# Softmax probabilities scaled before they are turned, and P·V made with the channels on partitions, in an eight-core hybrid encoder layer

**Profile.** One profiled execution on the slowest core, in us unless ns is written; L12 is line 12 of the kernel. 1 busy time (PEld: TensorE's weight loads), 2 busy tenths in 40 slices (PEclk: granted clock), 3 DMA queues, 4 the chain that ended last, 5 costly groups with the idle time before them and its releaser, 6 DMA issues.

```text
span 596.2 us, 8717 instructions; the slowest of 8 cores (589.0 to 596.2 us)
## 1 busy us (share of the span) xinstructions
PE 570.6 (96%) x2774; PEld 469.2 (79%) x2774; DVE 461.3 (77%) x635; ACT 348.6 (58%) x434; POOL 88.5 (15%) x99
## 2 busy tenths in 40 slices
PE   5989999999999999999999999999998799999996
PEld 2679888888888888888888888887777577888884
DVE  3987999869766776656688787778899897889792
ACT  3654445584927454542736654686597766776861
POOL 2000100753320120400400500050051000000000
PEclk9889999999999999999999999999999999999999
DMA  8952015663313112141337647446599999999950
GB/s 231 308 198 98 10 37 177 69 181 24 84 15 57 37 37 71 36 71 37 96 96 198 187 142 201 150 128 218 155 312 342 342 329 336 342 341 345 341 201 35
DMA packets 22158, 98.57 MB, mean 165 GB/s; under 512 B 2466, under 2 KB 2786, under 8 KB 16354
## 3 DMA queue, kind: packets, MB, share of 16 engines
q1 hardware_dynamic: 19730, 93.79, 48.1%
q10 hardware_dynamic: 2384, 4.23, 6.5%
HBM read 97.45 MB, written 0.56 MB: 164 GB/s over the span
## 4 chain that ended last, share of the span: by engine, by line
PE 79%; DVE 10%; issue 5%; DMA 3%; ACT 2%; DVEq 0%; SPq 0%; ACTq 0%
PE ps L1395 13%; PE ps L1397 13%; PE ps L1396 13%; PE ps L1403 8%; PE ps L1406 8%; PE ps L1404 8%; PE ps L1505 3%; DMA wraw<-wp 2%; PE ps L1519 2%; DVE llo L1267 2%; PE ps L1652 2%; PE ps L1521 2%; DVE xr L938 1%; DVE h_all L946 1%; PE ps L1538 1%
## 5 line engine op out<-in xcount | busy, mean ns | idle before, releaser
L1395 PE MATMUL ps<-h_all,whi 128*128 128x512 f32 (+1 forms) x336 | 134.8, 401 | 2.5 <-DVE wlo L960 1.3
L1397 PE MATMUL ps<-h_all,wlo 128*128 128x512 f32 (+1 forms) x336 | 131.3, 391 | 0.0
L1396 PE MATMUL ps<-h_all,whi 128*128 128x512 f32 (+1 forms) x336 | 131.1, 390 | 0.0
L1267 DVE TENSOR_TENSOR llo<-lraw,lhi 128x2048 fp32r<-128x2048 f32 x45 | 102.8, 2331 | 8.9 <-ACT lhi L809 8.7
L979 DVE SCALAR_TENSOR_TENSOR cacc<-praw,cols_sb,cacc 128x1024 f32<-128x1024 f32 x76 | 100.9, 1327 | 9.5 <-ACT cacc L602 1.7
L960 DVE TENSOR_TENSOR wlo<-wraw,whi 128x1024 fp32r<-128x1024 f32 x76 | 94.9, 1288 | 13.8 <-ACT whi L543 13.6
L543 ACT CAST whi<-wraw 128x1024 fp32r<-128x1024 f32 x76 | 77.9, 1048 | 20.2 <-DMA wraw<-wp 19.9
L809 ACT CAST lhi<-lraw 128x2048 fp32r<-128x2048 f32 x45 | 84.1, 1910 | 5.7 <-DMA lraw<-wp 3.9
L1395 PEld LDWEIGHTS ps<-h_all,whi 128*128 128x128 f32 x336 | 64.1, 191 | 17.4 <-issue 5.6
L574 ACT COPY praw<-ps 128x512 f32<-128x512 f32 x40 | 23.4, 584 | 87.3 <-PE ps L1397 87.3
L1397 PEld LDWEIGHTS ps<-h_all,wlo 128*128 128x128 f32 x336 | 63.9, 190 | 12.9
(11 more groups left out here) (259 smaller groups left out, 966.4 us busy)
## 6 DMA issues: line engine op xcount, KB each, us to landing
lraw<-wp SPq DMA_DIRECT2D x45, 1024.0 KB, 11.6
wraw<-wp SPq DMA_DIRECT2D x76, 512.0 KB, 6.1
seg<-cum_d ACTq DMA_DIRECT2D x16, 256.0 KB, 6.9
xr<-xt SPq DMA_DIRECT2D x4, 640.0 KB, 12.8
xr<-xt SPq DMA_DIRECT2D x4, 384.0 KB, 6.9
post<-post SPq DMA_DIRECT2D x2, 512.0 KB, 12.4
x_res<-x_own SPq DMA_DIRECT2D x1, 512.0 KB, 16.1
out<-result SPq DMA_DIRECT2D x2, 256.0 KB, 2.1
```

Of the source, the lines that this page charges most:

```text
L1267: ve.tensor_tensor(llo[m % RAW2][:], lraw[m % RAW2][:], lhi[m % RING2][:].bitcast(F32), ALU.subtract).then_inc(S("l_lo_done"), 1)
L1395: te.matmul(dst, wh[:, w], cols_(h_hi, k), start=k == 0, stop=False, skip_group_check=True)
L1396: te.matmul(dst, wh[:, w], cols_(h_lo, k), start=False, stop=False, skip_group_check=True)
L1397: ins = te.matmul(dst, wl[:, w], cols_(h_hi, k), start=False, stop=k == KT - 1, skip_group_check=True)
```

**Timings so far.**

| what | value |
|---|---|
| median of the timed runs | 593.7 us |
| the profiled execution's own time | 598.12 us |
| span of its slowest core | 596.2 us |
| spans of the eight cores | 589.0 to 596.2 us |
| PE busy | 570.6 us (96%) |
| DVE busy | 461.3 us (77%) |
| ACT busy | 348.6 us (58%) |
| granted clock of TensorE, windows from 165 to 335 us | 1.00 |
| PE waits in the window 165 to 335 us | 0.2 us |
| ACT copy of a PSUM bank, `praw<-ps` 128x512 | 584 ns |
| the chain that ended last: PE | 79% of the span |

**Reference program.**

```python
scores = jnp.einsum('bnqkrd,bnskd->bnkrqs', qb, kwin).astype(jnp.float32) * (Dh ** -0.5)
...
scores = jnp.where(valid[:, None, None][None], scores + bias[None], -jnp.inf)
sink_l = sink.astype(jnp.float32).reshape(KV, R)[None, None, :, :, None]
m = jnp.maximum(jnp.max(scores, axis=-1), sink_l)
p = jnp.exp(scores - m[..., None])
denom = jnp.sum(p, axis=-1) + jnp.exp(sink_l - m)
out = jnp.einsum('bnkrqs,bnskd->bnqkrd', p, vwin.astype(jnp.float32))
out = out / jnp.moveaxis(denom, -1, 2)[..., None]
return out.reshape(Bsz, L, H * Dh).astype(q.dtype)
...
y_attn = windowed_gqa(q, k, v, attn_sink[i]) @ w_attn_proj[i]
```

**Modification.**

- ScalarE multiplies the probabilities by 1/denominator before they are turned: 16 activations of 128x384 (`scale_probs`), in `END` of steps 4, 6, 8 and 10. The reciprocal moves on VectorE to a place ahead of the last tap of those steps' convolution.
- The first two heads of each unit are turned in a new slot `PRE`, behind the second half of the tile, and no longer in `MID`; the other two stay in `END`.
- In steps 5, 7, 9 and 11 ScalarE does the silu of the step before ahead of the move of the new tile's first half.
- P·V has v (64 columns of weights) stationary and two heads' turned probabilities (256 columns) moving; even heads go to array columns 0 to 63, odd heads to columns 64 to 127. Three key blocks and two halves make 6 matmuls a unit; before there were 12.
- The result has the channels on partitions. `turn_o`, `attn_out` and `o_sb` go away; ScalarE and VectorE split each unit's result into `o_hi` and `o_lo` right after its P·V, and the PSUM bank 2 is held until `o_lo` is written, where it was held until `attn_out`.

```diff
--- before.py
+++ after.py
@@ -92,6 +92,7 @@
 
 
 MID = [[] for _ in range(STEPS)]
+PRE = [[] for _ in range(STEPS)]
 END = [[] for _ in range(STEPS)]
 END[1] += [("q", 0)]
 END[2] += [("q", 1)]
@@ -102,8 +103,8 @@
 for _u in range(UNITS):
     for _j in range(2):
         (MID, END)[_j][4 + 2 * _u] += [("score", _u, _j)]
-        (MID, END)[_j][5 + 2 * _u] += [("turn_p", _u, _j)]
-MID[13] += [("turn_o",)]
+        (PRE, END)[_j][5 + 2 * _u] += [("turn_p", _u, _j)]
+SCALE_P = {4 + 2 * _u: _u for _u in range(UNITS)}
 POST = [[] for _ in range(STEPS)]
 _own = [("zg", _j, _k) for _j in range(4) for _k in range(KT)] + [("attn", _k) for _k in range(KT)]
 for _i, _n in ((13, 4), (14, 4), (15, 8), (16, 4), (17, 4), (18, 8), (19, 8)):
@@ -237,7 +238,6 @@
     sq = [[at(f"sq0{j}", [P, QK, 3 * CHUNK], r2 + 3 * j * K) for j in range(XQ)],
           [at(f"sq1{j}", [P, QK, 5 * CHUNK], r2 + off * K) for j, off in enumerate((12, 17, 0, 5))]]
     y = at("y", [P, INNER], r2)
-    o_sb = at("o_sb", [P, KT, 2, HEAD], r2 + 8 * K)
     seg = at("seg", [P, 2, QR, CHUNK], r2 + 12 * K)
     dt_tri = at("dt_tri", [P, 4, CHUNK], r2 + 16 * K)
     h_sb = at("h_sb", [P, 2, 4 * HEAD], r2 + 18 * K)
@@ -710,9 +710,14 @@
                 sc.activation(junk_y[:, 0:c1 - c0], y[:, c0:c1], ACT.Square, accum_out=stat[:, part:part + 1]
                               ).then_inc(S("y_squared"), 1)
 
-            def o_high():
-                act.wait_ge(S("o_turned"), 1)
-                sc.copy(o_hi[:].rearrange("p (a t) l -> p a (t l)", a=2), ps[:, 6:8, :]).then_inc(S("o_hi_done"), 1)
+            def scale_probs(a):
+                act.wait_ge(S("denominators"), a + 1)
+                for r in range(QR):
+                    sc.activation(prob[:, r, :], prob[:, r, :], ACT.Copy, scale=soft[:, a % 2, 4, r:r + 1]).then_inc(S("p_scaled"), 1)
+
+            def o_high(u):
+                act.wait_ge(S("pv_done"), u + 1)
+                sc.copy(o_hi[:, 2 * u:2 * u + 2, :], tiles_4(ps[:, 2, 256:512])).then_inc(S("o_hi_done"), 1)
 
             def fill(tags):
                 for tag in tags:
@@ -722,8 +727,8 @@
                         exps(tag[1])
                     elif tag[0] == "turn_p":
                         prob_moves(tag[1], tag[2])
-                    elif tag[0] == "turn_o":
-                        o_high()
+                    elif tag[0] == "pv":
+                        o_high(tag[1])
 
 
             for u in range(XQ):
@@ -767,6 +772,8 @@
 
             for i in range(1, STEPS):
                 q = pair_y(i)
+                if i - 1 in SCALE_P:
+                    tile_silu(i - 1)
                 tile_move(i, 0)
                 hi(PIECE["tile", i] + LEAD)
                 if q is not None:
@@ -775,7 +782,7 @@
                     dt_sums()
                 if i == TURN_Q:
                     q_turned()
-                if i != SUM_DT + 1:
+                if i != SUM_DT + 1 and i - 1 not in SCALE_P:
                     tile_silu(i - 1)
                 fill(MID[i])
                 if pair_prep(i) is not None:
@@ -785,6 +792,7 @@
                 if i == STEPS - 1:
                     middle_tap_part(0)
                 tile_move(i, 1)
+                fill(PRE[i])
                 if i < STEPS - 1:
                     middle_tap(i)
                 else:
@@ -793,6 +801,8 @@
                 if i == SUM_DT:
                     seg_load(0)
                 fill(END[i])
+                if i in SCALE_P:
+                    scale_probs(SCALE_P[i])
                 own_moves(POST[i][:3] if i == STEPS - 1 else POST[i])
 
             def root_table():
@@ -976,6 +986,8 @@
                 dve.wait_ge(S("tap_done"), i + 1)
                 dve.wait_ge(S("halo_done"), 4 * (i + 1))
                 for j in (0, 1, 3, 4):
+                    if j == 4 and i in SCALE_P:
+                        denominators(SCALE_P[i])
                     ins = ve.scalar_tensor_tensor(dst[:], src[:, :, j:j + CHUNK], w(j), dst[:], ALU.mult, ALU.add)
                     if j < TAPS - 1:
                         link(ins)
@@ -1171,30 +1183,19 @@
                 p = a % 2
                 dve.wait_ge(S("exp_done"), (a + 1) * (QR + 1))
                 link(ve.tensor_tensor(soft[:, p, 3, :], soft[:, p, 3, :], soft[:, p, 5, :], ALU.add))
-                link(ve.reciprocal(soft[:, p, 4, :], soft[:, p, 3, :]))
-
-            def attn_out(a):
-                t = 2 * a
-                dve.wait_ge(S("pv_done"), a + 1)
-                ve.tensor_tensor(o_sb[:, t:t + 2, :, :].rearrange("p t u e -> p (t u) e"),
-                                 ps[:, 2, 256:512].rearrange("p (r e) -> p r e", e=HEAD),
-                                 per_head(soft[:, a % 2, 4, :], HEAD), ALU.mult).then_inc(S("o_done"), 1)
-
-            def o_low():
-                dve.wait_ge(S("o_hi_done"), 1)
-                ve.tensor_tensor(o_lo[:].rearrange("p (a t) l -> p a (t l)", a=2), ps[:, 6:8, :],
-                                 o_hi[:].rearrange("p (a t) l -> p a (t l)", a=2).bitcast(F32), ALU.subtract).then_inc(S("o_lo_done"), 1)
+                ve.reciprocal(soft[:, p, 4, :], soft[:, p, 3, :]).then_inc(S("denominators"), 1)
+
+            def o_low(u):
+                dve.wait_ge(S("o_hi_done"), u + 1)
+                ve.tensor_tensor(o_lo[:, 2 * u:2 * u + 2, :], tiles_4(ps[:, 2, 256:512]), o_hi[:, 2 * u:2 * u + 2, :].bitcast(F32),
+                                 ALU.subtract).then_inc(S("o_lo_done"), 1)
 
             def fill(tags):
                 for tag in tags:
                     if tag[0] == "score":
                         biased(tag[1], tag[2])
-                    elif tag[0] == "turn_o":
-                        o_low()
-                    elif tag[0] == "turn_p" and tag[2] == 0:
-                        denominators(tag[1])
                     elif tag[0] == "pv":
-                        attn_out(tag[1])
+                        o_low(tag[1])
 
             dve.wait_ge(S("const_step"), 6)
             ve.scalar_tensor_tensor(dist[:], dist[:], -1.0, dist[:], ALU.mult, ALU.min).then_inc(S("dist_negated"), 1)
@@ -1634,7 +1635,7 @@
 
             def turn_p(a, half):
                 for r in (2 * half, 2 * half + 1):
-                    pe.wait_ge(S("exp_done"), a * (QR + 1) + r + 1)
+                    pe.wait_ge(S("p_scaled"), a * QR + r + 1)
                     bank = 7 - r % 2
                     take(bank)
                     for kb in range(3):
@@ -1645,14 +1646,15 @@
             def pv(a):
                 pe.wait_ge(S("pt_moved"), (a + 1) * QR)
                 take(2)
-                for r in range(QR):
-                    kv = head_at(a, r)[1]
-                    for kb in range(3):
-                        c = 256 + r * HEAD
-                        ins = te.matmul(ps[:, 2, c:c + HEAD], prob_t[:, r, kb * CHUNK:(kb + 1) * CHUNK],
-                                        v_sb[:, kb, kv * HEAD:(kv + 1) * HEAD], start=kb == 0, stop=kb == 2, skip_group_check=True)
+                for kb in range(3):
+                    for u in range(2):
+                        kv = head_at(a, u)[1]
+                        keys = slice(kb * CHUNK, (kb + 1) * CHUNK)
+                        ins = te.matmul(tiles_4(ps[u * HEAD:(u + 1) * HEAD, 2, 256:512]), v_sb[:, kb, kv * HEAD:(kv + 1) * HEAD],
+                                        prob_t[:].rearrange("p (r u) c -> p r u c", u=2)[:, :, u, keys], start=kb == 0, stop=kb == 2,
+                                        skip_group_check=True)
                 ins.then_inc(S("pv_done"), 1)
-                held[2] = ("o_done", a + 1)
+                held[2] = ("o_lo_done", a + 1)
 
             def own_rows(items):
                 for item in items:
@@ -1660,6 +1662,8 @@
                     if k == 0:
                         take(6)
                         take(7)
+                        if item[0] == "attn":
+                            pe.wait_ge(S("o_lo_done"), UNITS)
                     ready(n)
                     if item[0] == "zg":
                         a_hi, a_lo = h_hi[:, k, own(CHUNK)], h_lo[:, k, own(CHUNK)]
@@ -1670,20 +1674,9 @@
                     by_tokens([(ps[:, 6 + b, :], two_banks[b]) for b in range(2)], a_hi, a_lo, whi[n % RING1], wlo[n % RAW1],
                               k == 0, k == KT - 1).then_inc(S("piece_done"), 1)
 
-            def turn_o():
-
-                pe.wait_ge(S("o_done"), KV)
-                take(6)
-                take(7)
-                o_rows = o_sb[:].rearrange("p t u e -> p t (u e)")
-                for t in range(KT):
-                    ins = te.transpose(ps[:, 6 + t // 4, (t % 4) * P:(t % 4 + 1) * P], o_rows[:, t, :], ident[:])
-                ins.then_inc(S("o_turned"), 1)
-                held[6] = held[7] = ("o_lo_done", 1)
-
             def fill(tags):
                 for tag in tags:
-                    {"turn_o": turn_o, "q": q_rows, "score": score, "turn_p": turn_p, "pv": pv}[tag[0]](*tag[1:])
```

(1 more changed line is left out.)

**Effect.** New time over old: 1.0438, so slower.

The changed kernel takes 619.7 us (median), the kernel before 593.4 us: a ratio of 1.0438, 95% interval 1.0414 to 1.0463. It is 26.3 us slower. The profiled execution after is a typical one (619.83 us); the one before was 598.12 us, some 4 us above its own median, so the two spans differ by less. In some executions two or four cores ran at a lower granted clock than the others for much of the attention steps and took up to 10% longer; the numbers here leave those executions out, and of the version without the scalings, where every execution had such cores (median 625.3 us), they leave out those cores alone.

A forecast was written before the change was run, and what follows sets the result against it. The prediction took TensorE to bound the steps the change touches. From 593.7 us it added 20 us of waits and subtracted 5 us of gain, 609 us, then took 607 us for overlap, range 598 to 613.

The forecast's parts named there:

- TensorE bounds these steps: Steps the change touches: TensorE waited 0.2 us from 165 to 335 us, at full clock, so any new wait is loss.
- The gain of P·V and of the transposes, 5 us: TensorE: P·V falls from 2.7 to 1.7 us a unit, 4 us over four units; eight dropped transposes give some 0.8 us.
- The waits, 20 us: TensorE in steps 5, 6, 7, 9 and 11: waits made by ScalarE's new order sum to 20 us.
- for h in steps 9 and 11: ScalarE moves h only after scalings, silu, tile move and weight cast: TensorE waits 4.4 us in each step.
- for the bank that P·V holds in step 6: Bank 2 stays held until the result is split, behind h's move and the silu: about 4.0 us before y_parts.
- for the turns in step 5: Second pair of turns needs banks ScalarE empties late, behind silu, move, cast and decay exponentials: about 5.5 us.
- in step 7: Second pair of turns needs banks ScalarE empties late, behind silu, move and cast: about 1.8 us.
- the sum itself: Whole kernel: 593.7 us plus 20 us of waits minus 5 us of gain makes 609 us.
- The shading from 609 down to 607 us: Whole kernel: some of the estimates will overlap, so 607 us is taken instead of the net 609.
- The strongest way to the other side: Column halves overlap fully (gain 6.5 us), ScalarE catches up, only two h waits of 3 us stay: about 593 us.

**Why the prediction was right in its direction and wrong in its size.**

The main cause: TensorE, which bounds the steps with the attention work, waits seven times (22.5 us in all) for ScalarE, whose new order puts the silu and other work ahead of what TensorE needs next; and behind the four waits of over 4 us it runs at half its clock for 4 to 6 us, another 10.8 us. The new P·V and the transposes that went away give back 5.9 us. 593.4 + 22.5 + 10.8 - 5.9 is 620.8 us; measured were 619.7 us, 26.3 us above the kernel before (ratio 1.0438, interval 1.0414 to 1.0463). The prediction said 607 us, 598 to 613. Of the 12.7 us between, the clock behind the waits is the main term; the waits were also 2.5 us longer than summed.

- TensorE bounds these steps, so every wait is a loss: right. It waited 0.7 us there before.
- The gain of P·V and of the transposes, 5 us: right, a little small. The prediction took the overlap of column halves from that of the scores' row halves, 0.65 of the serial time; it was 1.45 us of 2.6 (twelve records at 216 ns, an estimate), 0.56. With this P·V alone, its probabilities unscaled and ScalarE's order as before but for the split of the result, the kernel took 587.45 us, 5.8 us less than before. The Trainium skill, "TensorE: Matmul & The Clock Gate", section on packing small matmuls, says that matmuls with few output channels run at the same time when their outputs lie in different column groups; the trace agrees (1.45 us against the 2.6 us in series).
- The waits, 20 us: right in place and nearly in size. Forecast and measured: for h in steps 9 and 11, 4.4 and 5.1 us each; for the bank that P·V holds in step 6, 4.0 and 4.2 us; for the turns in step 5, 5.5 and 5.9 us (0.6 of it for the silu), in step 7, 1.8 and 2.1 us. With the move of h put back ahead of the silu, the two waits for h fell to 2.7 us (613.0 us); with the split of the result ahead of the move of h as well, that of step 6 went (607.8 us); with the moves of turned probabilities ahead of the decay exponentials too, that of step 5 fell from 5.3 to 1.1 us. All three together, with the 16 scalings in place, took 602.4 us, 17.3 of the 26.3 us back. So the loss comes mostly from where ScalarE's work stands, not from how much of it there is.
- The step that failed is the sum itself: it priced a wait at its own length. TensorE pays again after it, a term that the prediction put at nothing and that measured 10.8 us. The profile of before had the clock at 1.00 in these steps because nothing waited there, and the prediction carried that 1.00 over to a kernel with 4 and 5 us gaps. With the four long gaps filled with dummy matmuls, whose results nobody uses, nothing that TensorE waits for came earlier, and yet the kernel took 612.0 us instead of 619.7. The same page of the Trainium skill, section on the clock gate, says that the low level is the default and activity lifts it; the traces agree: 0.50 behind 4.2 to 5.3 us of idle time, 1.00 behind the same waits when filled.
- The shading from 609 down to 607 us, because some waits "will overlap", had no row behind it. None overlapped: seven waits in five steps cannot, each begins after the one before is over. It moved the forecast the wrong way.
- The strongest way to the other side, ScalarE catching up and only two waits of 3 us left, did not come; ScalarE is 58% busy over the span, but ahead of both waits for h (steps 9 and 11) its pieces follow without a gap from the scaling to the move of h.

What stays open: what the 16 scalings cost by themselves. Without them, in the same order, the waits are 3.8 us shorter and the median span of a core is 3.1 us less (613.1 against 616.2 us), but no time of that whole kernel is at hand; and what they add in a better order was not measured. Nor is it known why the same short waits lower the clock in one trace and not in another.

**What to carry to other kernels.**

When work is added to an engine off the critical path, list what the bound engine needs from it next, in order, and put that first; a share of 58% busy says nothing of it. Price a new gap on TensorE at its length plus what the clock takes behind it: here 1.9 to 3.1 us behind gaps of 4.2 to 5.3 us, and 1.7 us behind one of 2.7 us. Read the clock of the kernel before only as the clock of a kernel without gaps. A matmul form that saves 1.27 us a unit, as here, is worth taking only where its operands do not come later by more than that.

**What the runs showed of the hardware that was not expected.**

- The clock fell also behind waits of 2.7 us (0.51 to 0.59 for 3 us, 1.7 us lost in each), and behind two short waits close together: 1.0 and 1.1 us with the long gaps filled (0.62 over 4 us), 0.6 and 1.1 us with ScalarE's order mended (0.57 over 4 us). The pair of 1.0 and 1.1 us in the changed kernel left it at 1.00. Short gaps cannot be called free.
- Adding 19 useless matmuls to the bound engine made the kernel 7.7 us faster (619.7 to 612.0 us).
- Matmuls with 64 output channels in alternating column halves took 0.56 of their estimated time in series (1.45 of 2.6 us) though both halves write one PSUM bank; the scores, in row halves and two banks, take 0.65 (0.85 of 1.3 us).
